# Output tiles of the last layer beside the last pair of attention heads

### What does this kernel compute?

```python
def layer_cd(x, xc, c, ...):
    ...
    y_c = fourier_mix(f, w_fourier)
    y_d = neighborhood_attn(q, k, v, ck, cv, rpb)
    y = jnp.concatenate([y_c, y_d], axis=-1) * jax.nn.silu(z)
    x = x + gate * (y @ w_out)
    ...
return rms_norm(x, final_norm_g)   # x * rsqrt(mean(x*x) + EPS) * g
```

### What was edited?

Twelve of the 16 output tiles are taken into the step loop of the last pair: tile `4(G-1) + p-3` at step `p` of quarter `G`, for `G` from 1 to 3 and `p` from 3 to 6. Four tiles follow the loop. The projection uses two PSUM banks (four more for tiles 13 and 14). The residual has two buffers, and gate and residual are computed in place. The mean square is computed on GpSimd. The barrier between the two stages is gone.

```diff
-    XT3 = [XT[0], XT[1], AR.alloc([D], F32)]
...
+    FG = EBGs[0].rearrange("p h a q -> p (h a q)")[:, 0:2 * D].bitcast(F32)
+    TAIL = 12
+
+    def out_tile(n):
+
+        hg, G, p, pack = STEPS[n]
+        return 4 * (G - 1) + p - 3 if hg == 3 and G >= 1 and p >= 3 else None
+
+    def out_bank(t, half):
+        return {13: 0, 14: 2}.get(t, 6) + half
+
+    def sp_out1(sp):
+        sp.wait_ge(ne_m, biased[3 * PER_HG - 1])
+        sp.dma_start(out=FG, in_=fg_d.partition_broadcast(128)).then_inc(d_fg, 16)
+
+        def xload(t):
+            if t >= 2:
+                sp.wait_ge(po_xn, 2 * (t - 1))
+            sp.dma_start(out=XT[t % 2], in_=xsrc(1, t)).then_inc(d_x[t % 2], 16)
+
+        xload(0)
+        xload(1)
+        for t in range(NTL):
+            if t + 2 < NTL:
+                xload(t + 2)
+            sp.wait_ge(po_y, t + 1)
+            sp.dma_start(out=out_d[t * 128:(t + 1) * 128, :], in_=XN[t % 4]).then_inc(d_ot[t % 4], 16)
...
+    def pool_out1(pool):
+        def rstd(t):
+            pool.wait_ge(po_sq, t + 1)
+            pool.tensor_scalar(MSQ[:, t:t + 1], SS[:, t:t + 1], 1.0 / D, EPS, op0=ALU.mult, op1=ALU.add).then_inc(po_ms, 1)
+            pool.wait_ge(po_ms, t + 1)
+            pool.tensor_tensor(RS[:, t:t + 1], MSQ[:, t:t + 1], NHB[:, 0:1], op=ALU.pow).then_inc(po_rs, 1)
...
+    def pe_project1(pe, t):
...
+        if t % 4 == 0:
+            pe.wait_ge(no_n, 13 + t // 4)
+            if t < TAIL:
+                pe.wait_ge(nz_d, 14 + t // 4)
+        for half in range(2):
+            prev = 12 if t == 15 else t - 1
+            if 0 < t < 13 or t == 15:
+                pe.wait_ge(po_t, 2 * prev + half + 1)
+            for k in range(KC):
+                m = pe.matmul(bank(out_bank(t, half)), YT[:, k, t * 128:(t + 1) * 128], W1[:, k, 0:512] if half == 0 else W0[:, k, 512:1024],
+                              start=(k == 0), stop=(k == KC - 1))
+            m.then_inc(po_pe, 1)
+
+    def dve_out1(dve, t):
...
+        for half in range(2):
+            sl = slice(half * 512, (half + 1) * 512)
+            dve.wait_ge(po_pe, 2 * t + half + 1)
+            dve.tensor_tensor(XN[t % 4][:, sl], bank(out_bank(t, half)), GATE[:, 0, sl], op=ALU.mult).then_inc(po_t, 1)
+            if half == 0:
+                dve.wait_ge(d_x[t % 2], xt_count[t % 2] + 16 * (t // 2 + 1))
+            dve.wait_ge(po_t, 2 * t + half + 1)
+            dve.tensor_tensor(XN[t % 4][:, sl], XN[t % 4][:, sl], XT[t % 2][:, sl], op=ALU.add).then_inc(po_xn, 1)
...
@@ pe_na, step n
             if n >= 1:
                 values(n - 1)
+            if out_tile(n) is not None:
+                pe_project1(pe, out_tile(n))
         values(len(STEPS) - 1)
+        for t in range(TAIL, NTL):
+            pe_project1(pe, t)
@@ act_na, step n
+            if out_tile(n) is not None and out_tile(n) >= 1:
+                act_square1(act, out_tile(n) - 1)
         from_unit(15)
+        for t in range(TAIL - 1, NTL):
+            act_square1(act, t)
@@ dve_na, step n
+            if out_tile(n) is not None:
+                dve_out1(dve, out_tile(n))
+                if out_tile(n) >= 2:
+                    dve_scale1(dve, out_tile(n) - 2)
         divide(15)
         finish(15)
+        for t in range(TAIL, NTL):
+            dve_scale1(dve, t - 2)
+            dve_out1(dve, t)
+        for t in range(NTL - 2, NTL):
+            dve_scale1(dve, t)
```

More of the change, by code:

```diff
@@ L263, in xslot @@
     def xslot(ph, t):
[L264 to L268, removed]
+        return t % 4
+    for ph, n in (('norm0', NT), ('out0', NT)):
         for t in range(n):
@@ L1467, in build @@
                     FILLS.append((kind, hg + 1, b))
+    d_fg = sem("fg_landed")
+    po_pe, po_t, po_sq, po_ms, po_rs, po_y = (sem("out_projected"), sem("out_gated"), sem("out_squares"), sem("out_meansq"),
+                                              sem("out_rstd"), sem("out_scaled"))
+    po_xn = sem("out_xn")
+    d_ot, ot_at = d_st, [128, 128, 0, 0]
+    XN = [AR.alloc([D], F32) for _ in range(4)]
+    FG = EBGs[0].rearrange("p h a q -> p (h a q)")[:, 0:2 * D].bitcast(F32)
+    TAIL = 12
@@ new lines, in out_tile @@
+    def out_tile(n):
[17 more added lines that the diff above has]
+            sp.dma_start(out=out_d[t * 128:(t + 1) * 128, :], in_=XN[t % 4]).then_inc(d_ot[t % 4], 16)
+        for i in range(4):
+            sp.wait_ge(d_ot[i], ot_at[i] + 16 * len(range(i, NTL, 4)))
@@ new lines, in pool_out1 @@
+    def pool_out1(pool):
[4 more added lines that the diff above has]
+            pool.tensor_tensor(RS[:, t:t + 1], MSQ[:, t:t + 1], NHB[:, 0:1], op=ALU.pow).then_inc(po_rs, 1)
+        for t in range(NTL):
+            rstd(t)
+    def pe_project1(pe, t):
+        if t == 0:
+            pe.wait_ge(d_w0, w0_at['out1'])
+            pe.wait_ge(d_w1, w1_at['out1'])
+        if t % 4 == 0:
[10 more added lines that the diff above has]
+            m.then_inc(po_pe, 1)
@@ new lines, in dve_out1 @@
+    def dve_out1(dve, t):
+        if t == 0:
+            dve.wait_ge(d_g1, 16)
+        if t >= 4:
+            dve.wait_ge(d_ot[t % 4], ot_at[t % 4] + 16 * (t // 4))
+        for half in range(2):
[6 more added lines that the diff above has]
+            dve.tensor_tensor(XN[t % 4][:, sl], XN[t % 4][:, sl], XT[t % 2][:, sl], op=ALU.add).then_inc(po_xn, 1)
@@ L1469, in nth_of, with dve_scale1, act_square1 @@
+    def dve_scale1(dve, t):
+        dve.wait_ge(po_rs, t + 1)
+        if t == 0:
+            dve.wait_ge(d_fg, 16)
+        dve.scalar_tensor_tensor(XN[t % 4], XN[t % 4], RS[:, t:t + 1], FG, op0=ALU.mult, op1=ALU.mult).then_inc(po_y, 1)
+    def act_square1(act, t):
+        act.wait_ge(po_xn, 2 * (t + 1))
+        if t > 0:
+            act.wait_ge(po_sq, t)
+        act.activation(NJUNK[:], XN[t % 4], AF.Square, accum_out=SS[:, t:t + 1]).then_inc(po_sq, 1)
     def nth_of(f):
@@ L1529, in fill @@
                 pe.wait_ge(nz_d, nth_of(f - 2))
+            if kind == 'z' and hg == 3 and b >= 2:
+                pe.wait_ge(po_t, 8 * (b - 1))
             w0 = c0 + {'q': 0, 'k': 128, 'z': 256}[kind]
@@ L1701, in _ @@
             sp_four(sp)
-            phase_end(sp, 'sp')
             phase_end(sp, 'sp')
@@ L1715, in _ @@
             pe_na(pe)
-            phase_end(pe, 'pe')
-            pe_out1(pe)
         @block.scalar
@@ L1728, in _ @@
             act_na(act)
-            phase_end(act, 'act')
-            act_out1(act)
         @block.vector
@@ L1741, in _ @@
             dve_na(dve)
-            phase_end(dve, 'dve')
-            dve_out1(dve)
         @block.gpsimd
@@ L1753, in _ @@
             pool_na(pool)
-            phase_end(pool, 'pool')
             pool_out1(pool)
```

### Where does the old version spend its time?

One profiled execution on the slowest core, in us unless ns is written; L12 is line 12 of the kernel. 1 busy time (PEld: TensorE's weight loads), 2 busy tenths in 40 slices (PEclk: granted clock), 3 DMA queues, 4 the chain that ended last, 5 costly groups with the idle time before them and its releaser, 6 DMA issues.

```text
span 1204.7 us, 19029 instructions; the slowest of 8 cores (1194.9 to 1204.7 us)
## 1 busy us (share of the span) xinstructions
PE 1007.2 (84%) x6260; PEld 409.2 (34%) x6260; DVE 655.0 (54%) x877; ACT 697.0 (58%) x909; POOL 90.9 (8%) x139
## 2 busy tenths in 40 slices
PE   5668878878998998988898986799899999985963
PEld 1234434422332332322343443344343333322421
DVE  0538666644233323241578887543314876867676
ACT  2336753578897998979765653222136676754211
POOL 4111110000000000000011112000100100000001
PEclk9879998889999999999999989799999999988997
DMA  9993462580111110505013336520520403110555
GB/s 177 168 243 58 94 105 37 81 160 19 37 46 37 38 45 12 106 2 141 35 54 110 116 125 152 128 27 1 79 27 1 54 1 63 14 23 1 192 197 188
DMA packets 58331, 96.11 MB, mean 80 GB/s; under 512 B 17399, under 2 KB 39383, under 8 KB 57853
## 3 DMA queue, kind: packets, MB, share of 16 engines
q0 software_dynamic: 37648, 32.18, 20.1%
q1 hardware_dynamic: 20590, 62.72, 16.7%
HBM read 100.53 MB, written 16.81 MB: 97 GB/s over the span
## 4 chain that ended last, share of the span: by engine, by line
PE 51%; DVE 16%; issue 12%; DMA 10%; ACT 8%; POOL 1%; DVEq 1%; another core or an unknown queue 1%; SPq 0%; ACTq 0%; POOLq 0%
PE PS L769 6%; PE PS L1533 6%; PE PS L780 5%; PE PS L785 4%; ACT ARENA L828 4%; DMA YT<-w_ada 4%; PE PS L801 3%; PE PS L947 3%; PE PS L1512 3%; PE PS L1293 2%; PE PS L1285 2%; PE PS L1565 2%; PE PS L1545 2%; PE PS L592 2%; DMA YT<-x 1%
## 5 line engine op out<-in xcount | busy, mean ns | idle before, releaser
L828 ACT ACTIVATE ARENA<-PS 128x1024 bf16<-128x1024 f32 (+1 forms) x296 | 279.8, 1013 | 43.4 <-PE PS L769 42.0
L1623 ACT ACTIVATE ARENA<-PS 128x1024 bf16<-128x1024 f32 (+1 forms) x112 | 108.0, 995 | 54.6 <-PE PS L1545 54.5
L769 PE MATMUL PS<-ARENA 64*128 64x512 bf16 (+1 forms) x592 | 116.5, 391 | 18.3 <-ACT ARENA L828 9.6
L780 PE MATMUL PS<-ARENA 128*64 128x512 bf16 (+1 forms) x592 | 118.3, 396 | 9.4 <-DVE YT L842 9.2
L785 PE MATMUL PS<-ARENA 128*64 128x512 bf16 (+1 forms) x592 | 115.2, 385 | 5.9 <-DVE ARENA L838 5.5
L1533 PE MATMUL PS<-HT,W 128*128 128x512 bf16 (+1 forms) x416 | 96.0, 377 | 0.2 <-ACT ARENA L1601 0.2
L848 DVE TENSOR_SCALAR YT<-PS,VT 128x512 bf16<-128x512 f32 (+1 forms) x20 | 13.9, 697 | 143.8 <-PE PS L801 143.8
L947 PE MATMUL PS<-HT,W 128*128 128x512 bf16 (+1 forms) x320 | 68.9, 370 | 10.2 <-ACT ARENA L1030 6.5
L1186 PE MATMUL PS<-W,YT 128*128 128x512 bf16 x256 | 60.5, 396 | 19.5 <-DVE ARENA L1208 13.0
L769 PEld LDWEIGHTS PS<-ARENA 64*128 64x128 bf16 x592 | 30.4, 93 | 128.6 <-issue 128.6
L964 PE MATMUL PS<-ARENA,YT 128*128 128x512 bf16 x288 | 69.7, 397 | 3.7 <-DVE ARENA L1099 2.1
(11 more groups left out here) (220 smaller groups left out, 1603.0 us busy)
## 6 DMA issues: line engine op xcount, KB each, us to landing
YT<-w_ada POOLq DMA_DIRECT2D x12, 1024.0 KB, 14.2
XTB<-x SPq DMA_DIRECT2D x16, 512.0 KB, 7.7
xs<-ARENA SPq DMA_DIRECT2D x16, 512.0 KB, 2.9
out<-ARENA SPq DMA_DIRECT2D x16, 512.0 KB, 3.0
W<-w_in POOLq DMA_DIRECT2D x6, 1024.0 KB, 29.4
XTB<-xs SPq DMA_DIRECT2D x11, 512.0 KB, 4.5
ARENA<-ARENA SPq DMA_DIRECT2D x64, 82.7 KB, 2.1
ARENA<-x SPq DMA_DIRECT2D x10, 512.0 KB, 4.2
```

The source lines that it names most:

```text
L769: m = pe.matmul(PSt[n % 2][:, h * 512:h * 512 + qn], KT[64 * h:64 * (h + 1), kt * 128:(kt + 1) * 128], QT[64 * h:64 * (h + 1), p, q0:q0 + ...
L780: pe.matmul(bank(4 + u % 2)[64 * h:64 * (h + 1), 0:qn], VA0[:, kt, 128 * h:128 * h + 64], PTs[n % 4][:, h, 0:qn], start=first, stop=last)
L828: act.activation(PTs[n % 4][:, :, 0:qn], PSt[n % 2][:, :].rearrange("p (a n) -> p a n", a=2)[:, :, 0:qn], AF.Exp, scale=0.125).then_inc(at ...
L1623: act.activation(PT[n % 3][:, :, 0:used], PSt[n % 2][:, :].rearrange("p (h q) -> p h q", h=2)[:, :, 0:used], AF.Exp).then_inc(ne_a, 1)
```

### How fast was the old version?

| | before |
|---|---|
| time, median of 3 runs | 1207.08 us (1205.27 to 1209.73) |
| profiled execution: time, span of its slowest core | 1206.25 us, 1204.7 us |
| TensorE busy | 1007.2 us (84%) |
| VectorE busy | 655.0 us (54%) |
| ScalarE busy | 697.0 us (58%) |
| GpSimd busy | 90.9 us (8%) |
| mean granted TensorE clock of that core | 0.941 |

### What did the forecast say?

VectorE's list plus its waits was taken to bound the kernel: attention ending at 1154 us plus 27.5 gave a span of 1181; load waits of 24.5 and projection waits of 4.5 made 1210, a time of 1211 us, range 1191 to 1223.

### Did it help?

Change in run time: +1.1%.

| | before | after |
|---|---|---|
| time, median of 7 runs each | 1207.08 us (1202.75 to 1212.4) | 1218.67 us (1213.98 to 1227.21) |
| ratio to before, 95% interval | | 1.0106 (1.0069 to 1.0144) |
| span of the slowest core in the profiled execution | 1204.7 us (core 5) | 1212.4 us (core 2) |

The change makes the kernel 1.1% slower. All traces behind this point are read on core 2, whose mean granted clock was 0.938 to 0.948 in each.

What follows compares the result with a forecast made beforehand.

Steps and rivals of the forecast that it cites:

- VectorE's list is moved, not shortened: Last pair of heads: twelve tiles fill VectorE's idle time there; its work stays the same except the mean square, moved to GpSimd.
- The load waits: Output tiles on SyncE's queue: seven tiles each wait 3.5 us for a load issued behind a store, 24.5 us.
- the time from a scaling to the landed load: SyncE's queue: from the end of a scaling to the end of the load issued behind it, 5.2 us.
- what a load can hide behind: VectorE in the moved tiles: only one mask multiply and one gate multiply, 1.6 us, cover a load.
- The waits for the projection: First tile of each quarter: matmuls start only once the heads' output is written, 1.5 us three times, 4.5 us.
- The stage behind the loop: Last four tiles to the end: half a tile of matmuls, four tiles at 4.2 us, square, power, scaling, store; 27.5 us.
- The work added to the loop: VectorE in the last pair: twelve tiles at 4.2 us less two times 1.3 us, 48 us more work.
- idle time used: VectorE in the last pair of heads: the moved tiles fill 7 us of its idle time.
- The strongest way to the other side: Residual loads land in time or mostly so, VectorE runs through, time 1185 us; faster overall was given 0.27.

### Why was the prediction right, and where its terms were off?

The prediction was 1211 us, 0.3% above the kernel before, called a little slower or no change, with a chance of 0.38 for slower; measured were 1218.67 us, 1.1% above. It named the mechanism and the number of waits for loads rightly, and sized both kinds of wait too small.

**The main cause.** The change is slower because each load of a residual tile stands behind a store on SyncE's queue, and that store waits for VectorE to scale a tile, two tiles after its additions. So the load was issued only after a scaling, and the addition that needed it could have started little over a microsecond after that scaling. VectorE, which does the list that sets the end, stood still for this seven times, 28.6 us in all (25.9 to 30.0 on the eight cores). The trace shows it on SyncE's queue: nothing was issued between 1101.05 and 1115.74 us, then the store, and the load 0.43 us later, though the load's buffer had been free since 1099.4 us. With the loads put ahead of the stores and nothing else altered, these waits are zero and the kernel took 1190.4 us, a ratio of 0.9883 to the kernel before where the change had 1.0106: 2.2% of 1207 us, 27 us.

The Trainium skill says in "DMA: Bandwidth & Descriptors", section "Anatomy of one DMA — SWDGE (gpsimd) path", that DMA engines don't wait on semaphores and that "any semaphore wait happens on the issuing sequencer before dispatch". The section follows a transfer issued by GpSimd; on SyncE's queue here the trace agrees, with a load held for the 16.8 us from its free buffer to its issue at 1116.17 us.

**VectorE's list is moved, not shortened.** The prediction held that putting twelve tiles beside the attention only fills idle time of an engine that has to do them anyway. Right. From the output of the last pair's first quarter to the end, on one core, VectorE was busy and idle as follows (from the windows of each trace):

| kernel | stages, us | VectorE busy | idle | ratio to before |
|---|---|---|---|---|
| before | 124.1 | 89.6 | 34.5 | |
| the change | 137.4 | 87.4 | 50.0 | 1.0106 |
| the change, loads ahead of stores | 110.9 | 87.4 | 23.5 | 0.9883 |
| the change, TensorE's wait later | 128.0 | 87.3 | 40.7 | 1.0017 |
| the change, no tile in the loop | 114.4 | 87.1 | 27.3 | 0.9891 |
| loads ahead of stores and TensorE's wait later | 104.3 | 87.4 | 16.9 | 0.9855 |

The busy column is nearly constant (the 2.2 us are the mean squares, now on GpSimd). The ratios come in the order of the idle column, and what the stretch gained or lost agrees with the ratio on 1207 us to within 4 us.

**Where the gain went.** Three parts can be told apart. The rest of the change without the move (mean square on GpSimd, no barrier, the first loads ahead of the stage) is worth 1.1%: with all tiles behind the loop the kernel took 1190.8 us, a ratio of 0.9891. The largest difference in its trace is VectorE's wait for the power, 12.9 us before and 1.3 now: before, VectorE wrote each mean square itself and then stood still until GpSimd had the power of it. No run takes these items one by one, so that share is read from the trace and not shown by a run. The move itself, with loads in time, gives nothing that the runs can tell from that (0.9883 against 0.9891; on the eight cores the stretch takes 110.7 to 113.2 us with it and 110.7 to 114.4 without): it finds 7.6 us in which VectorE was idle in the loop, and pays 11 us of waits for projections there. All tiles behind the loop and the loads ahead of the stores as well was not run; 6.8 us of load waits were left there to be won, so the move may even cost a little. And the order of the queue takes back more than 2%.

**The load waits, 24.5 us predicted, 28.6 measured.** Their number, seven, and where they fall were right, and so was the time from a scaling to the landed load, taken as 5.2 us: the seven are 4.4 to 6.4 us, 5.1 in the mean. Too large was what a load can hide behind, taken as 1.6 us: from the end of the scaling at 1115.67 us to the end of the gate multiply at 1116.94 it is 1.3 us, and 0.9 to 1.3 us in the seven. The mask multiplies and the gate multiply there take 0.76 and 0.68 us in the trace, and each starts about a tenth of a microsecond before the instruction ahead of it ends. From the landing to the addition some 0.16 us more pass, and the sum took 3.5 us a wait where 5.2 less 1.6 is 3.6; the seven waits are 4.1 us in the mean.

**The waits for the projection, 4.5 us predicted, 10.9 measured in the loop.** This is the term that was sized worst. One wait of 1.5 us was counted at each quarter's first tile; they are 1.6, 3.0 and 2.7 us, and the other gate multiplies add 3.6. Two things stand behind it, which no run separates. The matmuls start only when the attention output is written, and they then run at a lower granted clock, behind a stretch in which TensorE had mostly stood still. The windows of the changed kernel's trace ahead of and during the last quarter's first tile, core 2 (span, busy by engine, clock behind the last bracket):

```profile
1132.00:1147.90 15.90, 6.42 (x35) 2.17 (x34) 10.66 (x14) 6.78 (x9) 1.75 (x4) 0.79 0.38 133
1147.90:1154.00 6.10, 5.70 (x22) 2.18 (x24) 2.32 (x5) 0.00 (x0) 0.00 (x0) 0.72 0.00 0
```

TensorE was busy for 6.4 of 15.9 us, its granted clock in the next 6.1 us was 0.72, a mean over its two levels of 1.2 and 2.4 GHz, and sixteen matmuls of a tile took 5.3 us there (3.6 us for the first tile of all, at a granted clock of 1.00, which is 2.4 GHz). With seven of a first tile's matmuls let go ahead of the wait, the projection waits over both stages fell from 13.7 to 4.4 us and the ratio from 1.0106 to 1.0017.

**The stage behind the loop, 27.5 us predicted, 25.7 measured.** Near, though its first matmuls ran at a granted clock of 0.66 (1186.9 to 1191.5 us), of which the prediction does not speak. So the largest removal, some 65 us, was sized well. The work added to the loop was taken as 48 us and is 69.6 - 26.2 = 43.4: the durations of the added instructions come to 45.9 us without the gaps that the prediction counted in, and neighbours overlap.

**The sum.** The loop was to grow by 48 + 24.5 + 4.5 - 7 = 70 us and grew by 77.9 (111.7 - 33.8): 43.4 of work, 28.6 and 10.9 of the two waits, less 5 of idle time used. The forecast of 1211 us was 8 us below the measured 1218.67. The two waits are 4.1 and 6.4 us larger than thought and the idle time used 2 us smaller, while the work is 4.6 us and the last stage 1.8 us smaller: 6 us in all. The other 2 us are not traced to a term, and that the forecast came so near is in part luck, for the errors of the terms partly cancel.

**The strongest way to the other side** was that the loads land in time, with 1185 us. They didn't in the change, and when they were put ahead of the stores, the kernel took 1190.4 us.

### What carries over to other kernels?

Moving work of the engine that limits both stages from one into the other can give back only that engine's idle time there (7.6 us here), however much of a stage disappears (65 us); sum its list over both stages first, and then ask which of its waits go and which come. On a queue that issues in the order of the program, as SyncE's did here, ask for each load which wait stands in front of it, its own or a store's: ahead of the store it had 6.8 us or more to land in, behind it 1.3 us. And where a product's last factor is late, let the matmuls on the other factors go ahead: that took 9 us of waits away.

### What was not expected?

- The move beside the attention is worth nothing measurable by itself. With the loads in time the kernel ran at 0.9883 of before, and with all tiles behind the loop, with three times as long an output stage (79.7 us against 26.7), at 0.9891.
- A wait on VectorE is passed on: while it stood for the loads, TensorE's projections for the attention gate (L1537) waited 11.4 us for VectorE's gate multiplies, and 0.6 us with the loads ahead. TensorE's mean granted clock over the loop was 0.86, 0.90 with the loads ahead, and 0.94 with its own wait moved too.
- The seven loads that VectorE waited for, each of 512 KB and issued right behind a store of the same size, took between 3.9 and 5.9 us in one trace, with nothing else issued on SyncE's queue meanwhile.
